# A fused decoder layer on one core: turns of the decode weights spread over other items, aligned window copies, one product per chunk for expert ids

## The edit

Three things are edited. The six chunks of a group's decode weights are no longer turned in one run: those of group 0 stand one behind each of the key items 2 to 7 of group 1, those of group 1 behind value items 1, 3, 5 and 7 of group 0 and two behind its last window-value item. A window copy is split into 496 runs of 8192 B and a rest of 16 runs of 8064 B, where it had 512 runs of 8188 B; that makes two DMAs of one. The id product of a unit takes all 128 slots at once against the 6 columns of one expert or the 12 columns of the unit's two parts, in 5 matmuls instead of 5, 10 or 20, and VectorE takes each part's rows with a copy of its own.

```diff
@@ -61,6 +61,16 @@
     return (k - 4) // QB if k >= 4 and (k - 4) % QB == QB - 1 else None
 
 
+def turned_after(i):
+
+    if (NCH + 2) + 2 <= i < (NCH + 2) + NCH:
+        return [(0, i - (NCH + 2) - 2)]
+    kind, g, n = ITEMS[i]
+    if kind == "v" and g == 0 and n % 2:
+        return [(1, n // 2)]
+    return [(1, 4), (1, 5)] if kind == "wv" and g == 0 and n == 1 else []
+
+
 def aux_table():
 
     place = {}
@@ -69,15 +79,14 @@
             place["back", finished(k)] = len(place)
         for i in items_of(k):
             kind, g, n = ITEMS[i]
-            if kind == "v" and n == 0:
-                for q in range(6):
-                    place["turn", g, q] = len(place)
             if kind == "k" or kind == "wk" and n == 1:
                 place[kind, g, n] = len(place)
             if kind == "v" and n == NCH - 1:
                 place["out", g, 0] = len(place)
             if kind == "wv" and n == 1:
                 place["out", g, 1] = len(place)
+            for g, q in turned_after(i):
+                place["turn", g, q] = len(place)
     return place
 
 
@@ -131,6 +140,9 @@
 NTAKEN = NW + 2
 
 NLATE = 6
+
+RUN = 2048
+RUNS = (PAST - 1) * W // (16 * RUN)
 
 COPY_AT = sorted([AT["qk", n] for n in range(4, 16, 2)] + [AT["v", 0], AT["v", 2], AT["vs", 0], AT["v", QB + 2]])
 assert len(COPY_AT) == 2 * NS - NLATE
@@ -735,14 +747,15 @@
             def ids(j):
                 pe.wait_ge(oh_set, j + 1)
                 if j >= 1:
-                    pe.wait_ge(id_step, j)
+                    pe.wait_ge(id_step, SENT[j])
                 else:
                     pe.wait_ge(tables_moved, 4)
-                for p, first, n, _ in UNITS[j]:
-                    for of in bands(first, n):
-                        for t in range(TT):
-                            n_ = rows_of[t]
-                            last = mm(pb[5][of, 0:6], lhsT=oh[0:n_, t, of], rhs=comb[0:n_, t, p, :], start=(t == 0), stop=(t == QB))
+                p, q = UNITS[j][0][0], UNITS[j][-1][0]
+                to = pb[5][:, 0:6] if q == p else pb[5][:, 0:12].rearrange("p (a b) -> p a b", b=6)
+                for t in range(TT):
+                    n_ = rows_of[t]
+                    of = comb[0:n_, t, p, :] if q == p else comb[0:n_, t, p:q + 1:q - p, :]
+                    last = mm(to, lhsT=oh[0:n_, t, :], rhs=of, start=(t == 0), stop=(t == QB))
                 last.then_inc(id_ready, 1)
 
             def turn_rows(j):
@@ -848,7 +861,7 @@
             pe.wait_ge(yB_set, NU)
             pe.wait_ge(yA_set, NU)
             pe.wait_ge(aT_set, NU)
-            pe.wait_ge(id_step, NU)
+            pe.wait_ge(id_step, NSENT)
             more = pe.value_load(over[0:1, 0:1], min_val=0, max_val=OVER)
             with pe.If(more > 0):
                 with pe.Fori(0, more) as i:
@@ -1154,8 +1167,9 @@
             def take_ids(j):
                 before_ = j - AHEAD
                 dve.wait_ge(id_ready, j + 1)
-                V.tensor_copy(idc[j % 2], pb[5][:, 0:6]).then_inc(id_step, 1)
-                dve.wait_ge(id_step, j + 1)
+                for i, (_, first, n, _) in enumerate(UNITS[j]):
+                    V.tensor_copy(idc[j % 2][first:first + n, :], pb[5][first:first + n, 6 * i:6 * i + 6]).then_inc(id_step, 1)
+                dve.wait_ge(id_step, SENT[j + 1])
                 if before_ >= 0:
                     dve.wait_ge(act_set, before_ + 1)
                     dve.wait_ge(sidx_set, before_ + 1)
@@ -1277,7 +1291,7 @@
                         last.then_inc(oh_set, 1)
                         dve.wait_ge(id_ready, j + (NU + 1))
                         V.tensor_copy(idc[0], pb[5][:, 0:6]).then_inc(id_step, 1)
-                        dve.wait_ge(id_step, j + (NU + 1))
+                        dve.wait_ge(id_step, j + (NSENT + 1))
                         place_ids(idc[0], 0, j * 5 + (5 * NU + 3))
                         dve.wait_ge(xg_turned, j + (2 * NU + 1))
                         V.tensor_copy(xT[:, 0, 4:8, :].rearrange("p a b -> p (a b)"), pb[3][:, :]).then_inc(xTb_set, 1)
@@ -1532,7 +1546,7 @@
                 n_ = rows_of[t]
                 sp.wait_ge(y_step, added_by(0, t))
                 sp.dma_start(O["y"][t * P:t * P + n_, :], x[0:n_, t, :]).then_inc(win_out, 16)
-            sp.wait_ge(win_out, 16 * (2 * NS + TT))
+            sp.wait_ge(win_out, 16 * (2 * 2 * NS + TT))
             sp.wait_ge(big_out, 16 * 10)
             sp.wait_ge(kv_out, 16 * 8)
 
@@ -1602,9 +1616,11 @@
         def copy_window(engine, n, done):
 
             name, out, b = ("win_k", "win_k_s", n) if n < NS else ("win_v", "win_v_s", n - NS)
-            to, of = (t.rearrange("r c -> (r c)").rearrange("(x y n) -> y x n", x=2, n=PAST - 1)
-                      for t in (O[out][b, 0:PAST - 1, :], I[name][b, 1:PAST, :]))
-            engine.dma_start(to, of).then_inc(done, 16)
+            to, of = (t.rearrange("r c -> (r c)") for t in (O[out][b, 0:PAST - 1, :], I[name][b, 1:PAST, :]))
+            cut = RUNS * 16 * RUN
+            engine.dma_start(to[0:cut].rearrange("(x y n) -> y x n", x=RUNS, y=16), of[0:cut].rearrange("(x y n) -> y x n", x=RUNS, y=16)
+                             ).then_inc(done, 16)
+            engine.dma_start(to[cut:].rearrange("(y n) -> y n", y=16), of[cut:].rearrange("(y n) -> y n", y=16)).then_inc(done, 16)
 
         def load_item(engine, i, half):
 
@@ -1934,25 +1950,25 @@
                                           start=(pr == 0), stop=(pr == NP - 1))
                 last.then_inc(ring_used, 1)
 
-            def turn_weights(g):
-                pe.wait_ge(pAB_ready, 2 * g + 1)
-                for q in range(4):
-                    pe.wait_ge(aux_free, AUX["turn", g, q])
+            def turn_weights(g, q):
+                pe.wait_ge(pAB_ready, 2 * g + 1 if q < 4 else 2 * g + 2)
+                pe.wait_ge(aux_free, AUX["turn", g, q])
+                if q < 4:
                     for j in range(4):
                         last = turn(pb[6][:, j * P:j * P + P], sA[g][:, (4 * q + j) * P:(4 * q + j + 1) * P], ident)
                     last.then_inc(aux_ready, 1)
-                pe.wait_ge(pAB_ready, 2 * g + 2)
-                pe.wait_ge(aux_free, AUX["turn", g, 4])
-                for j in range(3):
-                    turn(pb[6][:, j * P:j * P + P], sB[g][:, j * P:j * P + P], ident)
-                turn(pb[6][0:NS, 3 * P:4 * P], sA[g][:, PAST:PAST + NS], ident).then_inc(aux_ready, 1)
-                pe.wait_ge(aux_free, AUX["turn", g, 5])
-                turn(pb[6][0:NS, 0:P], sB[g][:, WK:WK + NS], ident).then_inc(aux_ready, 1)
+                elif q == 4:
+                    for j in range(3):
+                        turn(pb[6][:, j * P:j * P + P], sB[g][:, j * P:j * P + P], ident)
+                    turn(pb[6][0:NS, 3 * P:4 * P], sA[g][:, PAST:PAST + NS], ident).then_inc(aux_ready, 1)
+                else:
+                    turn(pb[6][0:NS, 0:P], sB[g][:, WK:WK + NS], ident).then_inc(aux_ready, 1)
 
             def weigh_item(i):
                 kind, g, n = ITEMS[i]
                 if kind == "v" and n == 0:
-                    turn_weights(g)
+                    pe.wait_ge(aux_free, AUX["turn", g, 3] + 1)
+                if kind == "v" and n == NCH - 1:
                     pe.wait_ge(aux_free, AUX["turn", g, 5] + 1)
                 if n == 0 and (kind == "wv" or g):
                     pe.wait_ge(o8_set, 2 * g + (kind == "wv"))
@@ -2004,6 +2020,8 @@
                         score_item(i)
                     else:
                         weigh_item(i)
+                    for g, q in turned_after(i):
+                        turn_weights(g, q)
             tensor_after(pe)
 
         @block.vector
@@ -2223,15 +2241,15 @@
                     dve.wait_ge(part_max, parts + NCH + 3)
                     V.reduce_max(dnm[:, g, 0:1], pm[:, g, :], AX.X, negate=True).then_inc(d_max, 1)
 
-            def take_weights(g):
-                for q in range(4):
-                    dve.wait_ge(aux_ready, SIGNALS["turn", g, q])
+            def take_weights(g, q):
+                dve.wait_ge(aux_ready, SIGNALS["turn", g, q])
+                if q < 4:
                     V.tensor_copy(pdA[q], pb[6][:, :]).then_inc(aux_free, 1)
-                dve.wait_ge(aux_ready, SIGNALS["turn", g, 4])
-                V.tensor_copy(pdB, pb[6][:, 0:3 * P]).then_inc(part_max, 1)
-                V.tensor_copy(pdo[0], pb[6][0:NS, 3 * P:4 * P]).then_inc(aux_free, 1)
-                dve.wait_ge(aux_ready, SIGNALS["turn", g, 5])
-                V.tensor_copy(pdo[1], pb[6][0:NS, 0:P]).then_inc(aux_free, 1)
+                elif q == 4:
+                    V.tensor_copy(pdB, pb[6][:, 0:3 * P])
+                    V.tensor_copy(pdo[0], pb[6][0:NS, 3 * P:4 * P]).then_inc(aux_free, 1)
+                else:
+                    V.tensor_copy(pdo[1], pb[6][0:NS, 0:P]).then_inc(aux_free, 1)
 
             def place_out(g, m):
                 if m == 0:
@@ -2255,12 +2273,12 @@
```

(4 more changed lines are left out.)

## The program it belongs to

```python
def step(carry, xs):                      # decode, one cached page of 128 keys
    m, l, acc = carry
    s = einsum('bqhd,bkhd->bhqk', q, cache_k[pt]) * SCALE + dT[..., :, None] + rp[:, :, None, :]
    m_new = maximum(m, max(s, -1)); alpha = exp(m - m_new); p = exp(s - m_new[..., None])
    return m_new, l * alpha + sum(p, -1), acc * alpha[..., None] + einsum('bhqk,bkhd->bhqd', p, cache_v[pt])
...
win_k_s = concatenate([cache_win_k, k_new], 1)[:, 1:]      # 8 samples x 2048 rows x 512 floats; win_v_s likewise
...
def expert_block(xt, gt):                 # 64 experts, width 256, 8 per token
    a = silu(einsum('td,edf->tef', xt, w_gate)) * einsum('td,edf->tef', xt, w_up)
    return einsum('tef,efd->td', a * gt[..., None], w_down)
```

## Baseline

| | |
|---|---|
| median of 3 runs | 1298.18 us (1289.57 to 1298.71) |
| the profiled execution's own time | 1289.25 us, span 1287.6 us |
| TensorE busy | 1138.2 us, 88% |
| VectorE busy | 557.6 us, 43% |
| DMA | 457.96 MB, mean 356 GB/s |
| SyncE's queue (q1) | 347.84 MB, 69.2% of 16 engines' span |
| ScalarE's queue (q10, six window copies among it) | 27.27 MB, 6.1% |
| chain that ended last | PE 67%, DMA 16%, DVE 6%, SPq 5% |
| a gate-and-up load of 2048 KB, issue to landing | 34.4 us (median) |

### Its profile

One profiled execution on the slowest core, in us unless ns is written; L12 is line 12 of the kernel. 1 busy time (PEld: TensorE's weight loads), 2 busy tenths in 40 slices (PEclk: granted clock), 3 DMA queues, 4 the chain that ended last, 5 costly groups with the idle time before them and its releaser, 6 DMA issues.

```text
span 1287.6 us, 21218 instructions
## 1 busy us (share of the span) xinstructions
PE 1138.2 (88%) x7512; PEld 563.3 (44%) x7512; DVE 557.6 (43%) x1582; ACT 238.5 (19%) x544; POOL 250.1 (19%) x296
## 2 busy tenths in 40 slices
PE   3999999977788787999989999988998989998992
PEld 1677875434453334445444434333333433333440
DVE  2446476134453333244754444434344334443435
ACT  2142343122343134013110101001000101000100
POOL 0200000042433230000012232322122212222221
PEclk9999999997898787999999999999899989999996
DMA  9979999999999989999789999999999999999965
GB/s 369 422 289 343 366 366 352 330 343 374 340 390 338 327 301 404 400 342 349 303 336 323 326 387 376 399 393 389 396 398 398 391 398 387 399 403 391 365 169 157
DMA packets 91420, 457.96 MB, mean 356 GB/s; under 512 B 14608, under 2 KB 15152, under 8 KB 74544
## 3 DMA queue, kind: packets, MB, share of 16 engines
q1 hardware_dynamic: 59568, 347.84, 69.2%
q0 software_dynamic: 27472, 81.48, 20.2%
q10 hardware_dynamic: 4272, 27.27, 6.1%
HBM read 432.02 MB, written 103.63 MB: 416 GB/s over the span
## 4 chain that ended last, share of the span: by engine, by line
PE 67%; DMA 16%; DVE 6%; SPq 5%; issue 4%; ACT 1%; POOLq 0%; DVEq 0%
PE banks L770 20%; PE banks L794 10%; PE banks L1801 7%; PE banks L603 4%; PE banks L1791 4%; DMA reg_w<-in_w_down 3%; DMA hT<-in_w_gate_up 3%; DMA reg_q<-in_w_gate_up 3%; PE banks L757 2%; PE banks L745 2%; PE banks L665 2%; DVE reg_s L2057 2%; DMA reg_q<-in_cache_k 2%; SPq L1627 2%; SPq L1628 2%
## 5 line engine op out<-in xcount | busy, mean ns | idle before, releaser
L770 PE MATMUL banks<-reg_q,reg_w 128*32 128x512 f32 (+2 forms) x896 | 204.9, 610 | 11.7 <-issue 8.9
L794 PE MATMUL banks<-reg_q,reg_w 128*32 128x512 f32 (+2 forms) x584 | 132.7, 621 | 5.6 <-issue 5.0
L1553 POOL DMA_INDIRECT routed_sum<-reg_w,sidx x76 | 108.4, 1427 | 147.7 <-DVE reg_w L1246 63.9
L1190 DVE SCALAR_TENSOR_TENSOR reg_w<-banks,small,reg_w 128x256 f32<-128x256 f32 x44 | 21.3, 483 | 254.0 <-ACT reg_w L1399 254.0
L1399 ACT ACTIVATE reg_w<-banks 128x256 f32<-128x256 f32 x44 | 16.9, 385 | 542.1 <-PE banks L770 542.1
L1549 POOL DMA_INDIRECT reg_w<-h_rows,gidx x44 | 46.2, 1050 | 364.0 <-DVE gidx L1151 345.4
L770 PEld LDWEIGHTS banks<-reg_q,reg_w 128*32 128x32 f32 (+2 forms) x896 | 67.6, 130 | 112.2 <-issue 110.8
L770 PE MATMUL banks<-spare,reg_w 128*32 128x512 f32 (+2 forms) x320 | 102.3, 605 | 2.0 <-issue 2.0
L770 PE MATMUL banks<-reg_s,reg_w 128*32 128x512 f32 (+1 forms) x384 | 88.0, 613 | 7.5 <-issue 7.2
L770 PE MATMUL banks<-hT,reg_w 128*32 128x512 f32 (+2 forms) x384 | 88.0, 613 | 7.2 <-issue 6.7
L1801 PE MATMUL banks<-hT,reg_q 128*128 128x260 f32 x384 | 88.3, 389 | 3.9 <-DVE spare L2023 2.3
(11 more groups left out here) (382 smaller groups left out, 1654.8 us busy)
## 6 DMA issues: line engine op xcount, KB each, us to landing
reg_q<-in_w_gate_up SPq DMA_DIRECT2D x33, 2048.0 KB, 34.4
reg_q<-in_w_down SPq DMA_DIRECT2D x33, 1024.0 KB, 33.0
out_win_k_s<-in_win_k SPq DMA_DIRECT2D x8, 4094.0 KB
out_win_v_s<-in_win_v ACTq DMA_DIRECT2D x6, 4094.0 KB
reg_w<-in_w_ada SPq DMA_DIRECT2D x11, 2048.0 KB, 12.4
hT<-in_w_gate_up SPq DMA_DIRECT2D x11, 2048.0 KB, 32.1
spare<-in_w_gate_up SPq DMA_DIRECT2D x10, 2048.0 KB, 36.1
reg_s<-in_w_gate_up SPq DMA_DIRECT2D x10, 2048.0 KB, 35.4
```

The lines of the kernel that those rows point to most:

```text
L770: last = mm(pb[j % 2][of, :], lhsT=xT[:, j % 2, k, of], rhs=wgu[LOAD[p] % NBUF][:, k, :], start=(k == 0), stop=(k == KC - 1))
L794: last = mm(pb[6 + hh][of, :], lhsT=aT[:, j % 2, c, of], rhs=down_w(LOAD[p] % NBUF, c, hh), start=(c == 0), stop=(c == 1))
L1553: nc.gpsimd.indirect_dma_start(rsum[n], bass.IndirectOffsetOnAxis(ap=idx[0:of.stop - of.start, :], axis=0), y[of, u, :], None, bounds_chec ...
```

## Measured

Change in run time: -1.2%.

Timed in turn on one chip, the changed kernel took 1279.07 us (1273.09 to 1282.4, 4 runs) beside 1293.88 us before (1289.4 to 1298.71, 4 runs): a ratio of 0.988, with a 95% interval of 0.9846 to 0.9915. The forecast was 1281 us. The profiled execution after took 1278.37 us, with a span of 1276.3 us.

What follows compares the result with a forecast made beforehand. TensorE and DMA were both taken to run near their limit in the routed experts, with something holding both in the decode values. 1298 - 10 (ids) - 5 (turns) - 2 (copies) = 1281 us, range 1265 to 1297.

Steps and rivals of the forecast that it cites:

- 10 us for the id products: Routed experts: wider expert-id products free about 20 us of TensorE's queue; about half credited, as weight transfers have no idle share.
- 5 us for the turns: Decode attention: TensorE's 10.8 us of waits for VectorE between weight chunks go behind value items, not key items; 5 us credited.
- 2 us for the copies: Window copies: same bytes in straighter runs of 8192 B may save 2 us of scarce DMA time; doubled issues cost almost nothing.
- 0.4 us for five: Expert ids: five full-width products should take about 0.4 us, estimated from 1.16 us for twenty narrow ones and 0.74 for ten.
- strongest way to the other side: Experts: DMA alone sets the pace, saved TensorE time becomes weight waits, exposed score waits add 6 us: 1304 us; slower: 0.06.
- 6 us of new waits behind key items: Decode attention: chunks placed behind six key items wait exposed for that item's scores to be taken, adding about 6 us.

## Review

### Why the sum came out near and two of its terms did not

The forecast was 1281 us, from 1298 less 10 us for the id products, 5 us for the turns and 2 us for the copies. The kernel took 1279.07 us beside 1293.88 us. That the sum came so near is luck: a credit of 10 us that gave nothing stood beside one of 5 us that gave 10, and the kernel before ran about 4 us faster in the comparison than the 1298 us that the sum starts from. The main cause of the measured gain is the turns: spread alone they brought a ratio of 0.9922 (0.9897 to 0.9948), some 10 us of the whole change's 15 (ratio 0.988, 0.9846 to 0.9915). The copies alone brought 3.0 us (0.5 to 5.4) and the id products alone nothing (ratio 1.0002, 0.9978 to 1.0026). These add up to about 13 us, within the interval of the whole (11.0 to 19.9 us).

The step that failed is the credit for the id products. That the wide products would free about 20 us of TensorE's queue was right and even low: where 20 narrow products held TensorE for 1.16 us and ten for 0.67, five wide ones hold it for 0.29, and 24 units x 0.87 + 8 x 0.38 makes 24 us. (The forecast's 0.4 us for five does not follow from its two rows: 1.16 us for 20 and 0.74 for ten, continued to five, make 0.53.) That half of it, 10 us, would reach the end was a guess between two limits, and it was wrong. From about 800 us on the weights' transfers set the pace of the experts: both kernels move 394 to 396 GB/s from 820 to 1120 us, and TensorE's waits of 34 us in the experts became 51 us. With the id products changed alone, TensorE's waits grew by 16 us, and its gate-and-up products took 10.3 us longer than before, at a granted clock of 0.95 in the experts instead of 0.97. Two kernels with halved gate-and-up loads show it: there TensorE is busy in all of these 300 us, and the changed kernel goes through the experts 26.9 us faster than the one before, of which 23.9 us are its shorter id products. The forecast had this mechanism as its strongest way to the other side, with 1304 us. The mechanism came true for the ids; the price set against it, 6 us of new waits behind key items, came to 4.2 us, about what the old waits there had been, and did not make the kernel slower.

It could have been read from the trace of before. From 700 to 820 us TensorE never paused, at 346 to 387 GB/s; from 846 us on it waited for about 2 to 4 us in every second unit or so, at 391 to 400 GB/s. So TensorE set the pace in the first 190 of the experts' 606 us, and only there a shorter id product could count. Afterwards every saved microsecond only brought the next wait forward: the first long one came at 807.75 instead of 846.41 us.

The DMA share did not tell the two cases apart: it read 0.98 from 700 to 760 us and 1.02 from 760 to 820 us before, with TensorE busy throughout, and 1.01 to 1.02 from 820 to 1120 us, with waits. The Trainium skill, page "Perfetto Trace Analysis", section "Identifying the Most-Contended Engine", says to judge DMA by the use of HBM bandwidth, as occupancy over 16 engines misleads. This case's traces agree: a share of 0.98 goes with 340 GB/s and no wait of TensorE when loads are halved, and 1.02 with 396 GB/s and a wait in about every second unit when they are not.

The credit of 5 us for the turns was the second miss; it measured 10 (6.7 to 13.3). It was about half of the 10.8 us that TensorE was read to wait for VectorE in 12 places, and this reading counted six pauses twice: ahead of weight loads (6.1 us) and ahead of the matmuls behind them (4.7 us). With the last two chunks of each group and the value items behind them, TensorE's matmuls waited 8.8 us before and 6.3 us after, so that these waits account for only 2.5 us. That chunks behind key items would wait anew was right: with only the first group's turns spread, its chunks waited 4.2 us for scores where they had waited about 4.4 us, and the time fell by 3.2 us (0.3 to 6.3).

The term priced nothing beyond these waits, and how the rest is gained stays open. One reading is that a run of six turns holds up others: for 8 to 9 us TensorE freed no buffer of the ring, and over the decode attention its waits for transfers were 30 to 33 us in four traces with both runs of turns and 21 to 25 us in three with both spread, where the stretch was 7.9 us shorter on average. But with only the first group's turns spread those waits were 22.8 us in the one trace, and the stretch took 245.4 us, as long as in the kernel before (245.3). In the traces with both spread all waits together fell by 3.7 us on average, since some without a shown releaser took the place of those for transfers, and TensorE's busy time for the same products fell by 4.1 us, from 191.6 to 187.5 us, at a granted clock of 0.87 to 0.88 instead of 0.84 to 0.88. Whether the spread turns brought the shorter busy time stays open too, for one of the traces with both runs of turns was as short (187.19 us, at 0.88) as those without. That the spread turns are worth some 10 us is shown by running them alone; the way is not.

The copies' 2 us, a guess without a row under it, were about right at 3.0 (0.5 to 5.4). Whether the runs of 8192 B or the split into two DMAs did it was not tried.

The experts started 7.2 us earlier, and the end kept all of it. So the stretch that transfers pace passed on what let its loads start earlier, and swallowed nearly all that shortened the work between them.

### What to carry to other kernels

Before crediting work taken off an engine, look in each stretch at two numbers side by side: the rate of the transfers, against the highest that the kernel holds anywhere for long, and the engine's gaps. Where TensorE already waited every unit or two while the rate stood at that ceiling, its shorter work was worth nothing measurable, and "half" is not a cautious guess. To find out, halve the bytes: the kernel with lighter loads shows at once what the work would be worth. And a run of short turns through one PSUM bank can cost more than its own waits: here spreading two of them took 2.5 us off the waits at the turns and some 10 us off the kernel. Before pricing such a wait, see whether the row counts one pause twice, at the weight load and at the matmul.

### What the runs showed of the hardware

After most waits of a few microseconds the next products were slower. In the changed kernel's chain of waits (start, duration, what), the 64 gate-and-up products of a unit take 7.00 us in the flow and 8.77 us after a wait of 3.27 us:

```profile
1040.77 3.27 issue
1044.04 8.77 PE banks L783 x64
...
1057.83 7.00 PE banks L783 x64
```

The granted clock was 0.81 of full speed from 1044 to 1053 us, so that part of the stretch ran at 1.2 GHz, the lower of its two levels, and 1.00 (2.4 GHz) from 1057.8 to 1064.8. Of the eight such units that follow a wait of over 2 us in this trace, seven took 8.57 to 9.23 us and one 7.07 us, after a wait of 3.60 us. From 820 to 1120 us the clock was 0.94 in the changed kernel, and 1.00 with halved loads, when TensorE never waited. That fits with what taking the waits away gave, which is more than their length: the kernel before waited for 34 us in the experts, and with halved loads its time fell by 52.6 us (1291.34 to 1238.78).

The same bytes in runs of 8192 B took 5.8% of the engines' span in ScalarE's queue, at 8188 B 6.1%, at spans of 1287.9 and 1287.6 us: about 5% less; the split of each copy into two DMAs came with it and was not tried by itself. The Trainium skill, page "DMA: Bandwidth & Descriptors", section "How a descriptor splits into AXI transactions", says that a descriptor that does not start on a 256 B boundary fetches from the boundary below. By it a run of 8188 B mostly takes 33 transactions and an aligned one of 8192 B takes 32, some 3% by this estimate; the traces agree in direction, and the queue's share measures a little more.
